# First weight block multiplied in fp32, the input in two transfers, set-up vector work moved behind the heads, recurrent end reordered

### Which function is being tuned?

```python
def rms_norm(x, g):
    y = xf * lax.rsqrt(jnp.mean(xf * xf, axis=-1, keepdims=True) + RMS_EPS)
    return (y * g.astype(jnp.float32)).astype(x.dtype)

def moba_attention(x, w_qkv, w_o, cos, sin):
    qkv = x @ w_qkv
    q, k, v = jnp.split(qkv, 3, axis=-1)
    q = apply_rope(to_heads(q), cos, sin)
    k = apply_rope(to_heads(k), cos, sin)
    ...
    return out @ w_o

def rwkv7_time_mix(x, mu, w_rkv, ...):
    ...
    yn = ((y - mean) * lax.rsqrt(var + LNX_EPS)).reshape(B, S, D)
    yn = yn * lnx_w.astype(f32) + lnx_b.astype(f32)
    bonus = (jnp.sum(r * k * r_k.astype(f32), axis=-1, keepdims=True) * v).reshape(B, S, D)
    return ((yn + bonus).astype(x.dtype) * g) @ w_o

# second model, set-up that depends on no activation
def rope5(x, pos):
    ang = pos.astype(jnp.float32)[..., None] * inv
    ...
lam = (jnp.exp(jnp.sum(lq1 * lk1)) - jnp.exp(jnp.sum(lq2 * lk2)) + lambda_init)
mask = (chunk[:, None, :] <= qcb[:, :, None])[:, None, None]
log_a = -RG_C * r.astype(jnp.float32) * jax.nn.softplus(-lam.astype(jnp.float32))
```

### What does the change do?

The input comes in two transfers of 128 tokens, and only the first 32 rows of the vectors come before it; the rest and the small inputs of the second model are issued by GpSimd after the input has landed. The first weight block isn't split: TensorE multiplies it in fp32 with the fp32 activations (16 matmuls of 256 columns in place of 48), and its ring buffer is released by `used`. The second model's angles, mask, products and softplus, on VectorE and ScalarE, move from i = 0, 1, 2 of the heads' stage to i = 10, 11 and behind it. At the recurrent end, ScalarE's rounding of two blocks and VectorE's low part of one come ahead of the copy of the last solved half; one low part moves behind the output's own split; the filler ahead of the first transposes goes (3 wide matmuls), and that between the two chunks is 6 wide matmuls in place of 7. The filler at the start goes from 16 and 12 narrow matmuls to 10 and none.

```diff
+        direct_blocks = (0,)
+        moe_split = moe_first - len(direct_blocks)
+
+        def split_number(n):
+
+            return n - sum(1 for d in direct_blocks if d < n)
+
         def issue(eng, n):
 
             src = dense[n * P:(n + 1) * P, :] if n < moe_first else expert_block(0, n - moe_first)
             if n >= RING:
-                eng.wait_ge(taken, n - RING + 1)
+                if n - RING in direct_blocks:
+                    eng.wait_ge(used, n - RING + 1)
+                else:
+                    eng.wait_ge(taken, split_number(n - RING) + 1)
...
+                if n in direct_blocks:
+                    continue
...
+        class FirstNorm(Norm):
+
+
+            in_fp32 = True
+
+            def row_in(self, act, t):
+                if t == 0:
+                    act.wait_ge(x_in, 16)
+                else:
+                    act.wait_ge(setup_in, 32)
+
+            def columns_of(self, eng, b):
+                eng.wait_ge(turned, 4 * self.turns + b + 1)
+                for f in (2 * b, 2 * b + 1):
+                    src = pb[b][:, f % 2 * T:(f % 2 + 1) * T]
+                    if b < 2:
+                        ins = nc.scalar.activation(first32[:, f, :], src, ACT.Identity, scale=self.gain(f), bias=0.0)
+                    else:
+                        ins = nc.vector.tensor_scalar(first32[:, f, :], src, self.gain(f), None, ALU.mult)
+                ins.then_inc(at_ready[b], 1)
+
+            def act_columns(self, act):
+                self.columns_of(act, 0)
+                self.columns_of(act, 1)
+                for c in range(4):
+                    at_round(act, self.no, c, first32)
+                    if c == 1:
+                        round_to(act, 2)
+
+            def dve_columns(self, dve):
+                self.columns_of(dve, 2)
+                self.columns_of(dve, 3)
+                for c in range(4):
+                    at_rest(dve, self.no, c, first32)
+                    if c == 1:
+                        rest_to(dve, 2)
...
+        def to_features_direct(pe, m, bank, src):
+
+            pe.wait_ge(arrived[m % RING], 16 * (m // RING + 1))
+            for f in range(2):
+                for k in range(KT):
+                    if f == 0 and k % 2 == 0:
+                        pe.wait_ge(at_ready[k // 2], 1)
+                    ins = nc.tensor.matmul(bank[:, f * T:(f + 1) * T], ring[:, m % RING, k * 256 + f * P:k * 256 + (f + 1) * P],
+                                           src[:, k, :], start=(k == 0), stop=(k == KT - 1))
+            ins.then_inc(used, 1)
...
-                    sp.dma_start(resid[:], a["x"][0].rearrange("(t p) d -> p t d", p=P)).then_inc(x_in, 16)
+                    for t, sem_in in enumerate((x_in, setup_in)):
+                        sp.dma_start(resid[:, t, :], a["x"][0, t * P:(t + 1) * P, :]).then_inc(sem_in, 16)
                     feed(sp, 3)
...
+                    pool.wait_ge(x_in, 16)
+                    pool.wait_ge(setup_in, 32)
+                    pool.dma_start(vec[:, EARLY_ROWS:], a["vectors"][:, EARLY_ROWS:]).then_inc(lams_in, 16)
...
-                    act.dma_start(vec, a["vectors"]).then_inc(setup_in, 16)
+                    act.dma_start(vec[:, 0:EARLY_ROWS], a["vectors"][:, 0:EARLY_ROWS], allow_slow_non_contiguous=True).then_inc(setup_in, 16)
                     act.wait_ge(early_in, 16)
                     nc.scalar.activation(stat[:, 8:9], const("rms_eps"), ACT.Sqrt)
-                    act.wait_ge(x_in, 16)
                     norm.act_rows(act)
-                    act.wait_ge(setup_in, 16)
                     norm.act_columns(act)
 
                 @block.tensor
                 def _(pe):
                     pe.wait_ge(early_in, 16)
-                    keep_busy(7, 16, wide=False)
+                    keep_busy(7, 10, wide=False)
                     norm.pe(pe)
-                    keep_busy(7, 12, wide=False)
 
                 @block.vector
                 def _(dve):
                     norm.dve_rows(dve)
-                    rest_to(dve, 1)
-                    dve.wait_ge(setup_in, 16)
+                    dve.wait_ge(setup_in, 32)
                     norm.dve_columns(dve)
...
-                            to_features(pe, n0 + i, bank, None if i else no)
+                            if i == 0:
+                                to_features_direct(pe, n0, bank, first32)
+                            else:
+                                to_features(pe, n0 + i, bank, no if i == 1 else None)
...
-                        if i == 1:
+                        if i == 11:
+                            act.wait_ge(lams_in, 112)
                             act.wait_ge(two_ready, 2)
                             nc.scalar.activation(sp8[:, 1, :], sp8[:, 1, :], ACT.Exp).then_inc(two_exp, 1)
...
-                        if i == 2:
-                            act.wait_ge(two_ready, 3)
-                            nc.scalar.activation(sp8[:, 5, :], sp8[:, 2, :], ACT.Ln).then_inc(two_exp, 1)
...
+                    act.wait_ge(two_ready, 3)
+                    nc.scalar.activation(sp8[:, 5, :], sp8[:, 2, :], ACT.Ln).then_inc(two_exp, 1)
...
                         rest_to(dve, n0 + i + 3)
                         if i == 0:
                             dve.wait_ge(cst_in, 16)
-                            dve.wait_ge(lams_in, 96)
-                            products()
                         if 0 <= i - 2 <= 7:
                             rope(i - 2)
-                        if i == 1:
-                            rope_angles()
-                            visible()
-                        if i == 2:
-                            softplus()
                         if 0 <= i - 4 <= 7:
                             second_half(i - 4)
-                        if i >= 10:
-                            low_part(i - 10)
+                        if i == 10:
+                            low_part(0)
+                            dve.wait_ge(lams_in, 112)
+                            products()
+                            rope_angles()
+                        if i == 11:
+                            low_part(1)
+                            visible()
+                            softplus()
                     for c in (2, 3):
                         low_part(c)
...
                     root_of(act, 0)
+                    round_to(act, n0 + 2)
                     act.wait_ge(solved[0], 4 + U_LOW)
                     negate(U[upper, 0, :, :], eight(pb[2][upper, :])).then_inc(handed[0], 1)
-                    round_to(act, n0 + 2)
                     outputs(act, nc.scalar.copy, 1, 0)
...
                     bonus_term(dve, 1)
+                    rest_to(dve, n0 + 1)
                     dve.wait_ge(solved[1], 4 + U_LOW)
                     negate(U[upper, 1, :, :], eight(pb[3][upper, :])).then_inc(handed[1], 1)
                     scaled(dve, 0)
-                    rest_to(dve, n0 + 2)
                     outputs(dve, nc.vector.tensor_copy, 1, 1)
...
                     scaled(dve, 1)
-                    rest_to(dve, n0 + 3)
+                    rest_to(dve, n0 + 2)
                     for b in range(4):
                         dve.wait_ge(y_turned, b + 1)
                         w = slice(2 * b, 2 * b + 2)
@@ -2191,6 +2262,7 @@
                         ins.then_inc(at_ready[b], 1)
                     for c in range(4):
                         at_rest(dve, no, c)
+                    rest_to(dve, n0 + 3)
                     rest_to(dve, after + 1)
                     add_projected(dve, n0 + 4)
...
                 def _(pe):
-                    for par in range(2):
-                        pe.wait_ge(o_read[par], 2)
                     for t in range(TT):
-                        keep_busy(6, 3 + 4 * t)
+                        if t:
+                            keep_busy(7, 6)
+                            for par in range(2):
+                                pe.wait_ge(o_read[par], 2)
                         pe.wait_ge(y_ready, t + 1)
```

More of the change, by code:

```diff
@@ L99 @@
 EARLY = P + 2
+EARLY_ROWS = 32
 ROPE = CONST["causal"][0]
@@ L292, in build @@
         setup_in = sem("setup_in")
+        x_in = sem("x_in")
         cst_in = sem("cst_in")
@@ L385, in rest_to @@
                 rested[0] += 1
-                dve.wait_ge(hi_ready, n + 1)
+                if n in direct_blocks:
+                    continue
+                dve.wait_ge(hi_ready, split_number(n) + 1)
                 nc.vector.tensor_tensor(split[1][:, n % SPLITS, :], ring[:, n % RING, :],
@@ L390, in landed @@
         def landed(pe, m):
-            pe.wait_ge(taken, m + 1)
+            pe.wait_ge(taken, split_number(m) + 1)
         splitting, skipped = [0], [0]
@@ L428, in build @@
         class Norm:
+            in_fp32 = False
             def __init__(self, gain, bias=None, turns=0, then=None, look=SPLITS, parts=True, joined=True):
@@ L438, in __init__ @@
                 self.turns = turns
```

(24 more changed lines are left out.)

### Where does the old version spend its time?

The page is one execution under the profiler, slowest core; times in us unless marked ns, Lnnn a source line. Parts: engine busy times, 40 slices in busy tenths (PEclk is TensorE's granted clock), DMA queues, the critical chain, the costliest instruction groups (busy, mean ns, idle before and its releaser), DMA issues.

```text
span 2130.3 us, 31979 instructions
## 1 busy us (share of the span) xinstructions
PE 2062.8 (97%) x12604; PEld 1785.9 (84%) x12605; DVE 1732.2 (81%) x1995; ACT 1260.1 (59%) x1272; POOL 48.1 (2%) x83
## 2 busy tenths in 40 slices
PE   8999999998999999999999999999999999999996
PEld 7889996987789988889998878888888888888885
DVE  6758887787678878777787778888888888888986
ACT  5654445541354355753335777777777777777774
POOL 0000000000000000000000000000000000000000
PEclk9999999998899999999999999999999999999998
DMA  7357861301367643378874349998989898989993
GB/s 253 137 188 272 301 237 62 119 13 45 123 258 266 250 178 140 120 273 310 305 269 144 119 180 376 334 381 326 380 329 378 329 375 336 363 342 363 350 371 134
DMA packets 79070, 534.09 MB, mean 251 GB/s; under 512 B 11648, under 2 KB 13056, under 8 KB 15216
## 3 DMA queue, kind: packets, MB, share of 16 engines
q1 hardware_dynamic: 71440, 481.04, 60.3%
q0 software_dynamic: 7376, 51.25, 6.4%
q10 hardware_dynamic: 144, 0.26, 0.0%
HBM read 531.47 MB, written 1.05 MB: 250 GB/s over the span
## 4 chain that ended last, share of the span: by engine, by line
PE 81%; DVE 9%; ACT 5%; issue 4%; DMA 1%; ACTq 0%; DVEq 0%; SPq 0%
PE bank L749 26%; PE bank L2787 19%; PE bank L780 12%; PE bank L2830 11%; PE bank L760 3%; ACT weights_hi L2286 3%; PE bank L423 1%; DVE weights_lo L2292 1%; PE bank L2805 1%; DVE weights_lo L387 1%; ACT weights_hi L379 1%; DVE AT L2105 1%; DVE S L2104 1%; DMA ring<-in_dense 1%; DVE yacc L2924 0%
## 5 line engine op out<-in xcount | busy, mean ns | idle before, releaser
L2292 DVE TENSOR_TENSOR weights_lo<-ring,weights_hi 128x2048 fp32r<-128x2048 f32 x193 | 437.7, 2280 | 70.9 <-ACT weights_hi L2286 70.5
L749 PE MATMUL bank<-acts_hi,weights_hi 128*128 128x256 f32 x1600 | 458.6, 287 | 9.0 <-DVE acts_lo L538 4.7
L387 DVE TENSOR_TENSOR weights_lo<-ring,weights_hi 128x2048 fp32r<-128x2048 f32 x162 | 370.3, 2290 | 111.0 <-ACT weights_hi L379 109.6
L379 ACT CAST weights_hi<-ring 128x2048 fp32r<-128x2048 f32 x162 | 308.8, 1909 | 249.7 <-PE bank L749 224.6
L749 PE MATMUL bank<-acts_lo,weights_hi 128*128 128x256 f32 x1600 | 452.6, 283 | 0.0
L749 PE MATMUL bank<-acts_hi,weights_lo 128*128 128x256 f32 x1600 | 452.5, 283 | 0.0
L2286 ACT CAST weights_hi<-ring 128x2048 fp32r<-128x2048 f32 x192 | 367.9, 1917 | 76.1 <-PE bank L2787 46.4
L749 PEld LDWEIGHTS bank<-acts_hi,weights_hi 128*128 128x128 f32 x1600 | 306.7, 192 | 18.2 <-issue 12.9
L749 PEld LDWEIGHTS bank<-acts_lo,weights_hi 128*128 128x128 f32 x1600 | 306.8, 192 | 2.5 <-issue 1.4
L749 PEld LDWEIGHTS bank<-acts_hi,weights_lo 128*128 128x128 f32 x1600 | 306.8, 192 | 0.0
L2787 PE MATMUL bank<-weights_hi,xg_hi 128*128 128x512 f32 x768 | 303.9, 396 | 1.9 <-DVE weights_lo L2292 1.3
(11 more groups left out here) (465 smaller groups left out, 2912.0 us busy)
## 6 DMA issues: line engine op xcount, KB each, us to landing
ring<-in_experts SPq DMA_DIRECT2D x192, 1024.0 KB, 5.2
ring<-in_dense SPq DMA_DIRECT2D x162, 1024.0 KB, 5.0
ring_more<-in_experts SPq DMA_DIRECT2D x96, 1024.0 KB, 5.5
ada<-in_ada POOLq DMA_DIRECT2D x48, 1024.0 KB, 5.1
silu_c<-in_c SPq DMA_DIRECT2D x3, 512.0 KB, 6.3
resid<-in_x SPq DMA_DIRECT2D x1, 1024.0 KB, 6.6
out<-resid SPq DMA_DIRECT2D x2, 512.0 KB, 2.6
small<-in_consts SPq DMA_DIRECT2D x1, 649.5 KB, 9.4
```

The source lines that it names most:

```text
L379: nc.scalar.copy(split[0][:, n % SPLITS, :], ring[:, n % RING, :]).then_inc(hi_ready, 1)
L387: nc.vector.tensor_tensor(split[1][:, n % SPLITS, :], ring[:, n % RING, :], split[0][:, n % SPLITS, :].bitcast(F32), ALU.subtract).then_in ...
L749: ins = nc.tensor.matmul(bank[:, f * T:(f + 1) * T], split[w][:, m % SPLITS, k * 256 + f * P:k * 256 + (f + 1) * P], acts[x][:, k, :], sta ...
L2292: ins = nc.vector.tensor_tensor(split[1][:, at, lo:hi], place(j)[0][:, lo:hi], split[0][:, at, lo:hi].bitcast(F32), ALU.subtract)
```

### How long did it take before?

| what | value |
|---|---|
| time, median of 3 runs | 2130.27 us (2129.27 to 2133.96) |
| profiled execution, its own time | 2132.15 us |
| its span | 2130.3 us |
| TensorE (PE) busy | 2062.8 us, 97% |
| VectorE (DVE) busy | 1732.2 us, 81% |
| ScalarE (ACT) busy | 1260.1 us, 59% |
| mean granted TensorE clock | 0.982 |
| DMA | 534.09 MB, 251 GB/s over the span |
| chain that ended last | PE 81%, DVE 9%, ACT 5%, issue 4%, DMA 1% |

### What was predicted before the run?

TensorE was taken to bound the kernel almost everywhere, so savings count where it idled or ran filler. Terms of 4.8 + 2.8 + 2.2 = 9.8 us, less 1 us for new waits, gave 2121.5 us, range 2117 to 2127 us.

### What happened to the run time?

New time over old: 0.9956, so close to no change.

| | median | runs | ratio to the kernel before, 95% interval |
|---|---|---|---|
| before | 2133.69 us (2129.27 to 2136.01) | 9 | |
| changed | 2124.76 us (2120.41 to 2127.02) | 9 | 0.9956, 0.9947 to 0.9966 |

The changed kernel is faster by 8.9 us. The profiled execution of before took 2132.15 us (span 2130.3 us), that of the changed kernel 2127.02 us (span 2125.2 us). The two traces are thus 5.1 us apart, 3.8 us less than the medians.

A forecast was written before the change was run, and what follows sets the result against it.

The forecast's parts named there:

- The start: Kernel start: norm and first block ready at about 12, products ending at 18.9 in place of 23.68, about 4.8 us gained.
- 6.9 us was forecast: First weight block: sixteen fp32 matmuls of 256 columns at 0.43 us each take 6.9 us.
- the 2.85 us of idle that were to go: Heads' stage at 38.86: TensorE's wait for VectorE, held up by angles and mask, goes; about 2.8 us gained.
- the 1 us taken off for small new waits: Whole kernel: 1 us subtracted from the 9.8 us sum of gains for small new waits.
- the condition that the next splits keep up: Heads' stage: the about 2.8 us gain holds only if the second block's split keeps up.
- The vector work: Heads' stage: the second model's angles and mask leave the place where TensorE waits for VectorE; about 2.8 us gained.
- Its new place: At i = 10, VectorE sits idle 3.47 us; the rest of the moved work stays hidden under TensorE's block.
- The recurrent end: Before the last output copy: one of two low parts fits into VectorE's 3.99 us wait for TensorE; 2.2 us gained.
- The clock, the way to slower: Output projection: less filler leaves 1.2 GHz, costing 13 us, about 2134 us; chance of slower by over 0.2%: 0.03.
- the forecast 8.8: Whole kernel: the total gain, terms summing to 9.8 us with 1 us taken off, giving 2121.5 us.

### Why was the prediction right in its total, and where its steps were wrong?

**Main cause.** The kernel became 8.9 us faster (2133.69 to 2124.76 us), most of all because VectorE no longer works out the second model's angles and mask between two weight blocks that TensorE is about to need. With this work put back into the changed kernel, TensorE sat idle 10.00 us in place of 3.41 ahead of the matmul that rotates the second block's result, the heads' last copy of V came 7.2 us later, and the time was 2131.58 us, 6.8 us more (5 us by the ratios to the runs of before beside each). Moved alone in the kernel before, it gave 6.1 us by the median (2134.72 to 2128.66) and took 2.6 us of idle away in the trace. The reordered recurrent end gave 2 us in the traces. The earlier start of TensorE, the largest term of the forecast, gave little, since its first lead ended in a wait for the fourth weight block.

**The start, forecast 4.8 us: too low for the first block, and wrong in what remained of it.** The first block's products ended at 18.10 in place of 23.68, 5.6 us earlier, at 7.14 us for the block where 6.9 us was forecast. The forecast let this lead pass through whole and added the 2.85 us of idle that were to go. Both together would have been 7.6 us at the end of the heads; the trace has 3.8 us, and the 1 us taken off for small new waits covers a quarter of what is missing. The step that failed is the condition that the next splits keep up. The small inputs of the second model and the rest of the vectors, issued by GpSimd once the input was there, ran from 7.6 to 22.4 us beside the fourth block, which landed at 25.20 where it had landed at 21.15 before. ScalarE waited 6.50 us for it, TensorE was idle 3.41 us, and 3.4 us at half clock behind that cost another 1.5 us. The forecast had seen the small transfers leave the input's way, and had not asked whose way they would then be in. With them issued only once the eighth block had landed, the fourth landed at 16.95, the idle was 0.23 us, and the time was 2117.29 us. How much of the earlier start is owed to the input in two transfers alone wasn't measured.

**The fp32 product: faster for its block, worth nothing in the changed kernel.** With the first block split again the matmul that rotates the second block's result started 0.36 us later only and the time was 2119.69 us, not above the changed kernel's 2124.76. With GpSimd's small transfers held back until the eighth block had landed, splitting it again cost 4.4 us in the trace and 6.8 us in the time (2117.29 to 2124.07 us). So the fp32 product takes time off the path only if the fourth block doesn't hold the path.

**The vector work, forecast 2.8 us: right in direction, too small in the changed kernel.** In the kernel before, 2.85 us of idle was its price. Once TensorE starts earlier and the fourth block lands later, the same work would have stood between two late low parts and cost 6.6 us of idle. The price was taken from a schedule that the rest of the change does away with.

**Its new place: right.** The work at i = 10 and 11 delayed VectorE's first half of the last pair (it began at 103.53, though its scores were done at 101.2), but the lead over the kernel before was 3.8 us at the last V copy and 3.8 us at the last copy of the heads (118.72 against 122.54): none of it reached TensorE.

**The recurrent end, forecast 2.2 us: right in size, for another reason.** The forecast took one of two low parts, 2.2 us, out of VectorE's way and left the other. But the edit takes out both, one into VectorE's wait and one behind the output copy, and VectorE was ready for that copy 4.8 us after the solved half's copy in place of 9.19. It then waited 2.26 us for TensorE, whose products took 7.03 us at half clock, where the same line's took 3.71 us at full clock. So the copy followed after 7.02 us, and the projection started 2.0 us sooner by the chain. With the former order and filler put back it was 9.19 us again. That TensorE's limit lay where the forecast had put VectorE's is luck.

**The clock, the way to slower: didn't come.** With less filler the low stretch at the recurrent end was 17.1 us in place of 20.5, with 3.4 us more at 563.7; the three filler matmuls ahead of the projection took 4.27 us in place of 2.58, and the projection itself 21.84 us in place of 22.03. Where the low clock did cost was ahead of the output copy, and it was as low there in the kernel before: the same products took 7.09 us, and TensorE then waited 3.06 us for VectorE, whose low parts hid it.

**The total.** The terms that the two traces show, 3.8 and 2.0 us, make 5.8 us, and the traces' spans differ by 5.1 us. That the medians differ by 8.9 us, nearly the forecast 8.8, is in part the executions that were profiled: before's was 1.5 us under its median, the changed kernel's 2.3 us over. That the forecast sum came so near is luck: the start and the vector work together were forecast at 7.6 us and gave 3.8. A sum that meets the median doesn't prove its terms.

**Open.** Moving the vector work alone gave 6.1 us in the median when 2.6 us of idle went, and the changed kernel's runs lay 5 us above those with the first block split again, of which the heads' stage of the traces shows 1.0 us. In both cases the faster runs had the higher mean clock (up to 0.985 against 0.979 to 0.981, and 0.981 to 0.986 against 0.980 to 0.983). Whether the edits bring that about, or the executions just fell so, isn't settled.

### What carries over to other kernels?

When a transfer moves out of the way of what is urgent now, find what is urgent at its new place: here 0.6 MB of small transfers went from beside the input to beside the fourth weight block and took back more than half of the lead. After an edit that starts the main engine earlier, walk the next few buffers and write down when each lands; the first that is late sets what the edit is worth. A saving read off one schedule holds for that schedule: price two edits of one stretch together.

### What did the runs show of the hardware?

- A DMA queue with few bytes can take many of the engines' microseconds: from 12 to 25 us GpSimd's queue moved 0.54 MB in 34.8% of the engines' time, and the mean rate was 285 GB/s, where the kernel before had 421 GB/s in the same stretch. Its late start alone moved the fourth block's landing by 8.25 us (25.20 to 16.95).
- TensorE's low clock came behind idle time at the start of the kernel: after 3.41 us of idle 3.4 us at 1.2 GHz, after 10.00 us a stretch of 13.7 us, which began in the idle itself, and with 4.0 us of idle ahead of the first products again 3.4 us. Behind the 2.85 us of idle of the kernel before there was none.
- Executions of one kernel differ in how long the clock is low: the nine runs of the changed kernel had mean clocks of 0.980 to 0.983, and 0.003 of 2125 us at half rate is an estimate of 13 us at the lower clock. From 492 us on the changed kernel had a low stretch of 27.3 us and before one of 20.5 us from 495 us on, at nearly the same place in the work; the changed kernel's lead fell from 4.2 us ahead of them (499.1 against 494.9) to 0.7 us behind them (522.79 against 522.13), though the change touches nothing there. So a difference of 2 us in two traces is best read between two marks of one stage, and two kernels whose traces agree at every mark read here had medians 4.4 us apart (2119.69 and 2124.07 us).
- The same half clock cost nothing in one order of work and 2.26 us in the other: products that took 7.09 us in the kernel before were followed by 3.06 us in which TensorE waited for VectorE; they took 7.03 us in the changed kernel, where VectorE waited for them. The same line's products took 3.71 us at full clock.
